# Another order of TensorE's last steps in an attention stage: the last score transposes ahead of two value products, and each output transpose one place later

## The edit

TensorE's list after the last projection piece is reordered; no instruction is added or taken away, and no other engine's list changes. The transposes of the last unit (NU - 1 = 31) go ahead of the value products of head pairs 0 and 1. `turn(0)` goes ahead of `far_values(2)`, and `turn(1)` ahead of `far_values(3)`.

```diff
                         attend(v)
+            transposes(NU - 1)
             far_values(0)
             far_values(1)
-            transposes(NU - 1)
+            turn(0)
             far_values(2)
-            turn(0)
+            turn(1)
             far_values(3)
-            turn(1)
             turn(2)
             pe.wait_ge(lo_ok, NP)
             for u in range(3):
```

## What the kernel has to compute

```python
def dilated_attention(xn, k_sh, v_sh, w_q, w_o):
    q = (xn @ w_q).reshape(bsz, seq, N_DIL_GROUPS, DIL_HEADS, DIL_HEAD_DIM)
    for gi, (window, dilation) in enumerate(DIL_PATTERNS):   # (128,1) (512,4) (2048,16)
        o, lse = dilated_window_group(q[:, :, gi], k_sh[:, :, gi], v_sh[:, :, gi], window, dilation)
        outs.append(o); lses.append(lse)
    alpha = jax.nn.softmax(jnp.stack(lses, axis=0), axis=0)
    o = jnp.sum(alpha[..., None] * jnp.stack(outs, axis=0), axis=0)
    return o.reshape(bsz, seq, ATTN_OUT_WIDTH).astype(xn.dtype) @ w_o
```

## Baseline

| | |
|---|---|
| median of 3 runs | 1427.88 us (1426.88 to 1429.41) |
| the profiled execution | 1429.41 us, span 1427.7 us |
| TensorE (PE) busy | 1323.8 us, 93% of the span |
| VectorE (DVE) busy | 1037.3 us, 73% |
| ScalarE (ACT) busy | 855.8 us, 60% |
| GpSimd (POOL) busy | 339.0 us, 24% |
| mean granted clock of TensorE | 0.973 of full speed |
| DMA | 295.90 MB, mean 207 GB/s |

### One profiled run, no edit

The page is one execution under the profiler, slowest core; times in us unless marked ns, Lnnn a source line. Parts: engine busy times, 40 slices in busy tenths (PEclk is TensorE's granted clock), DMA queues, the critical chain, the costliest instruction groups (busy, mean ns, idle before and its releaser), DMA issues. The chain is left out here.

```text
span 1427.7 us, 28414 instructions
## 1 busy us (share of the span) xinstructions
PE 1323.8 (93%) x10965; PEld 1045.1 (73%) x10965; DVE 1037.3 (73%) x1397; ACT 855.8 (60%) x1308; POOL 339.0 (24%) x397
## 2 busy tenths in 40 slices
PE   6999989888899899999996999999988999999995
PEld 3687767767655788888774787878876888888773
DVE  6856756575733899999897427766456899999996
ACT  8645734455422588888883444445465588888882
POOL 2202024557600222223311100001120122233310
PEclk9999999999998999999998999999999999999998
DMA  6331301312561799999994432111133799999984
GB/s 197 118 118 59 119 16 28 84 33 73 185 265 52 253 385 382 388 378 382 381 352 150 139 93 89 60 60 60 61 147 118 247 397 392 385 384 374 378 325 184
DMA packets 159669, 295.90 MB, mean 207 GB/s; under 512 B 16989, under 2 KB 32477, under 8 KB 159568
## 3 DMA queue, kind: packets, MB, share of 16 engines
q1 hardware_dynamic: 150416, 278.21, 54.1%
q0 software_dynamic: 8928, 16.22, 3.0%
q10 hardware_dynamic: 224, 0.07, 0.0%
HBM read 280.35 MB, written 30.41 MB: 218 GB/s over the span
## 5 line engine op out<-in xcount | busy, mean ns | idle before, releaser
L1735 DVE TENSOR_TENSOR moe_wlo<-kept_raw,moe_whi 128x2048 fp32r<-128x2048 f32 x162 | 370.4, 2290 | 42.2 <-ACT moe_whi L1731 37.7
L1731 ACT ACTIVATE moe_whi<-kept_raw 128x2048 fp32r<-128x2048 f32 x192 | 365.5, 1919 | 45.6 <-DMA kept_raw<-in_moe_w_down_dram 17.7
L1742 PE MATMUL all_bank<-moe_whi,moe_xhi 128*128 128x512 f32 x512 | 204.0, 398 | 1.1 <-DVE moe_xlo L1791 1.1
L1743 PE MATMUL all_bank<-moe_wlo,moe_xhi 128*128 128x512 f32 x512 | 199.7, 390 | 0.0
L1744 PE MATMUL all_bank<-moe_whi,moe_xlo 128*128 128x512 f32 x512 | 199.7, 390 | 0.0
L1742 PEld LDWEIGHTS all_bank<-moe_whi,moe_xhi 128*128 128x128 f32 x512 | 96.1, 188 | 23.1 <-DVE moe_xlo L1791 1.5
L1744 PEld LDWEIGHTS all_bank<-moe_whi,moe_xlo 128*128 128x128 f32 x512 | 96.2, 188 | 20.6
L1743 PEld LDWEIGHTS all_bank<-moe_wlo,moe_xhi 128*128 128x128 f32 x512 | 96.3, 188 | 18.7
L1742 PE MATMUL all_bank<-moe_whi,moe_hhi 128*128 128x512 f32 x256 | 101.9, 398 | 4.0 <-issue 2.6
L2399 DVE SCALAR_TENSOR_TENSOR attn_wlo<-attn_xhat,all_par,attn_whi 128x512 fp32r<-128x512 f32 x64 | 43.8, 747 | 79.2 <-ACT attn_whi L2382 79.2
L1743 PE MATMUL all_bank<-moe_wlo,moe_hhi 128*128 128x512 f32 x256 | 101.1, 395 | 0.0
(11 more groups left out here) (461 smaller groups left out, 2865.6 us busy)
## 6 DMA issues: line engine op xcount, KB each, us to landing
kept_raw<-in_moe_w_gate_dram SPq DMA_DIRECT2D x64, 1024.0 KB, 11.6
kept_raw<-in_moe_w_up_dram SPq DMA_DIRECT2D x64, 1024.0 KB, 12.4
kept_raw<-in_moe_w_down_dram SPq DMA_DIRECT2D x64, 1024.0 KB, 11.4
attn_xhat<-in_w_kv_dram SPq DMA_DIRECT2D x10, 1024.0 KB, 5.0
attn_xhat<-in_attn_w_q_dram SPq DMA_DIRECT2D x6, 1024.0 KB, 4.9
all_h<-in_rwkv_w_k_dram SPq DMA_DIRECT2D x4, 1024.0 KB, 9.9
all_h<-in_rwkv_w_v_dram SPq DMA_DIRECT2D x4, 1024.0 KB, 5.0
all_h<-in_rwkv_w_r_dram SPq DMA_DIRECT2D x4, 1024.0 KB, 5.0
```

The lines of the kernel that those rows point to most:

```text
L1731: nc.scalar.activation(whi[slot % SPLITS][:, :], raw[slot % 6][:, :], ACT.Copy).then_inc(m["hi_ok"], 1)
L1735: nc.vector.tensor_tensor(wlo[slot % SPLITS][:, :], raw[slot % 6][:, :], whi[slot % SPLITS][:, :].bitcast(fp32), ALU.subtract).then_inc(m[ ...
L1742: nc.tensor.matmul(bank[b][:, :], hi[:, k0 + k, :], wh[:, k, :], start=begin and k == 0, stop=False)
L1743: nc.tensor.matmul(bank[b][:, :], hi[:, k0 + k, :], wl[:, k, :], start=False, stop=False)
```

## Forecast, written ahead of the run

TensorE and its feeding chain were taken to bound attention's end: 1054.38 + 3 x 0.49 + 4 x 1.76 = 1062.9, against 1062.0; 1427.9 + 0.9 = 1428.8 us, 8 times in 10 between 1426.9 and 1430.6.

## Timing with the edit

The kernel now needs 0.68% more time.

The changed kernel takes 1436.28 us (median of 10 runs, 1431.53 to 1444.05), the kernel before 1426.42 us (10 runs, 1424.36 to 1429.41). The ratio is 1.0068, with a 95% interval of 1.0052 to 1.0084: slower by about 9.7 us. I had forecast 1428.8 us, within 0.2%.

What follows compares the result with a forecast made beforehand.

Steps and rivals of the forecast that it cites:

- the idle stretch: End of attention: TensorE idle from about 1051.86 for 2.5 us, until the last unit's probabilities are ready at 1054.38.
- the price of the order alone: Third output transpose, end of attention: starts at 1062.9 instead of 1062.0, 0.9 us later, reaching the program's end whole.
- The list of durations: TensorE work from 1054.38 to the third output transpose: 3 x 0.49 us of transposes plus 4 x 1.76 us of value products.
- the durations behind the gap: After TensorE's wait: 0.49 us per block of four transposes, 1.76 us per pair of heads of value products.
- the rival: The hole lowers TensorE's clock to 0.78 for ten microseconds: 2.8 us more, 1431.6 us; slower in all had chance 0.11.
- the output transposes: End of attention: with the first output transpose before the third value product, VectorE no longer limits the third (1.83 us wait).

## Review

### Why the prediction was wrong: the clock was read as a mean, and taken for a side risk

**The main cause.** The last unit's transposes of the probabilities, put ahead of the first value products, leave TensorE idle for 2.57 us while ScalarE makes the probabilities. About 1.0 us into that wait its granted clock falls from 2.4 to 1.2 GHz (1.00 to 0.50), and it stays there for 20.48 us, through all these value products, three of the four output transposes and the first 2.3 us of the output product. The stage, from the transposes of the unit before the last to the first transposes of the normalised output, takes 40.62 us instead of 30.91. With the same order and filler matmuls in the gap the clock stayed at full speed and the kernel took 1425.49 us, ratio 0.9992 (0.9971 to 1.0013) to the kernel before. With the old order and only the gap added it fell in the same way and the kernel took 1437.94 us, ratio 1.0085 (1.0056 to 1.0115). This gap is both needed and enough. The share of the half clock in the 9.71 us of the stage is 40.62 - 31.59 (gap filled) = 9.03 us; half of the 18.92 us that TensorE was busy at 0.50 is 9.46.

**Right: the idle stretch.** The forecast was 2.5 us of idle time ahead of the last unit's transposes; the trace shows 2.57.

**Right: the price of the order alone.** The list of durations, with most of the gap given back where the old order waited 1.83 us for VectorE, gave 0.9 us. With the gap filled, the stage took 31.59 us against 30.91, 0.68 more. The third output transpose, the point up to which the list was added, started 11.59 us into the stage and without a wait, against 10.80 before.

**Wrong: the durations behind the gap.** The sum of the prediction took 1.76 us for the value products of each pair of heads and 0.49 us for each block of four transposes, durations at full clock, and applied them behind the new idle stretch as they were. In the changed kernel a pair takes (1062.17 - 1055.45) / 2 = 3.36 us, at a granted clock of 0.50. This is the step that failed.

**Mis-sized: the rival.** The prediction named the clock as the strongest way to slower, but priced it at 2.8 us: ten microseconds of work at 0.78. The ten microseconds were near, as the 18.92 us at 0.50 are 9.46 us of work at full clock; the clock was not. The 0.78 was the mean of a six-microsecond stretch of the expert stage, and no level of the clock; at 0.50 the same sum gives 10 x (1/0.50 - 1) = 10.0 us. The kernel before, asked in shorter stretches, shows it (length, busy us of PE, PEld, DVE, ACT, POOL, granted clock, DMA share, GB/s):

```profile
1096.00:1098.00 2.00, 0.40 (x3) 0.32 (x3) 0.28 (x2) 0.31 (x1) 0.25 (x1) 0.82 0.00 0
1098.00:1100.00 2.00, 2.00 (x10) 2.00 (x11) 1.73 (x10) 1.99 (x3) 0.70 (x1) 0.50 0.46 116
1100.00:1102.00 2.00, 2.00 (x16) 1.92 (x14) 1.73 (x9) 2.00 (x2) 0.00 (x0) 0.82 1.04 382
```

```profile
1097.80 4.31 PE L2222 MATMUL all_bank<-all_ident 128*128 128x128 f32 x24 [1.60 <-PEq L219]
```

There the clock fell to 0.50 inside a wait of 1.60 us of TensorE, so the kernel before already held a row that shows a short wait doing it. It also held a wait as long as the planned gap: 2.52 us, where the first unit of attention begins. The clock stood at 1.00 in the wait, fell about 0.6 us after TensorE had begun again, and was back at about 865.2:

```profile
861.18 0.46 PE L2861 MATMUL all_bank<-all_chmask 128*128 128x128 f32 x2 [2.52 <-issue]
```

```profile
858.66:861.18 2.52, 0.00 (x1) 0.03 (x1) 2.38 (x4) 0.00 (x0) 0.00 (x0) 1.00 0.47 181
861.50:861.75 0.25, 0.25 (x4) 0.18 (x4) 0.07 (x1) 0.00 (x0) 0.00 (x0) 1.00 0.00 0
861.75:862.00 0.25, 0.25 (x3) 0.17 (x5) 0.22 (x1) 0.00 (x0) 0.00 (x0) 0.56 0.00 0
862.00:864.00 2.00, 2.00 (x9) 1.18 (x6) 0.70 (x2) 0.00 (x0) 0.00 (x0) 0.50 0.00 0
865.00:865.25 0.25, 0.25 (x2) 0.19 (x1) 0.00 (x0) 0.25 (x1) 0.00 (x0) 0.61 0.00 0
865.50:866.00 0.50, 0.50 (x4) 0.41 (x3) 0.00 (x0) 0.50 (x4) 0.00 (x0) 1.00 0.00 0
```

So the chance of 0.11 for slower in all was too small: in the trace before, waits of 1.60 and 2.52 us had a fall in or just behind them and one of 1.83 us had none, and a gap of 2.5 us should have weighed at least evenly.

The Trainium skill, "TensorE: Matmul & The Clock Gate", section "What's actually happening", says that the throttled clock is the default and that activity releases it, with 1.2 and 2.4 GHz as the two states one sees. The traces agree on the states: the stretches free of a change read 0.50 or 1.00. On the release they show that activity was not always enough, as 18.92 us of TensorE busy without a break passed at 0.50. Its section "Terms" prices a throttled time at that time x (1 - K/N), K/N being the share of the clock that is passed on. An estimate by that page for the 20.48 us here is 10.2 us; the measurement is 9.03, and 1.56 of those microseconds TensorE was idle anyway.

**Why the low clock lasted so long.** In the changed kernel the clock rose at 1073.46, 2.3 us after the output product's 512-column matmuls had begun at 1071.20. In the kernel with only the gap added it rose at about 1071.4, 2.4 us after they began at 1069.04. With twelve such matmuls added right behind the gap it rose at about 1058.8, 5.0 us after the first, and the value products then ran at full clock, as they do before; the kernel took 1430.52 us in spite of the added work (ratio 1.002, 0.9998 to 1.0042). So the length of the low clock depends on what TensorE does behind the gap and is no fixed time. Which property of the work decides is not shown, and it is not simply 512 columns: in the expert stage of the kernel before the clock rose at about 1100.7, after 2.9 us in which TensorE did nothing but transposes of 128 columns (the row at 1097.80). The value products and transposes that passed at 0.50 behind the gap did not lower a clock that was high.

**Right, with no gain behind it: the output transposes.** Moving them forward takes the 1.83 us wait for VectorE away, the prediction said. Moved alone, they leave two waits of 0.85 and 0.77 us instead of one, the third output transpose starts at 1061.98 instead of 1062.00, and the kernel took 1426.45 us (ratio 1.0009, 0.9987 to 1.0031). With the last unit's transposes moved too and the gap filled, this wait is gone, and that pays for most of the gap.

**Open.** Which property of a wait decides whether the clock falls is not settled, and its length alone does not: 1.83, 0.84 and 0.85 us left it at 1.00, while 1.60 us in the expert stage and 2.57 us, in each of the three kernels that were profiled with it, took it down, 1.0 to 1.5 us after TensorE's last matmul, and after 2.52 us it fell only when TensorE was at work again. That the changed kernel's runs spread more (1431.53 to 1444.05) than those of before in the same comparison (1424.36 to 1429.41) fits a low clock of varying length, but only one execution's stretches were read.

### What to carry to other kernels

Before you move work of TensorE ahead of something that is not ready, ask how long TensorE will stand idle and what work follows: the new order with its gap filled cost under 1 us in the stage, and the half clock behind the gap 9. Where such a gap threatens, leave ready work in it. With the first pair of heads' products (1.76 us) left in the gap the clock stayed at 1.00 and the kernel took 1422.65 us, ratio 0.9985 (0.9963 to 1.0007), and filler matmuls that compute nothing of use kept it as well. Read the granted clock in stretches short enough to show its two levels, since a mean of 0.78 is no level.

### What the runs showed of the hardware that was not expected

- The clock stayed at 0.50 for 18.92 us in which TensorE was busy without a break, with value products of 64 columns and transposes of 128 and in the last 2.3 us with 512-column matmuls, while the same work ran at 1.00 where the clock was high when it began.
- It fell within an idle stretch, about 1.0 us after TensorE's last matmul in the changed kernel, 1.3 us with only the gap added, and 1.5 us in the kernel with the twelve added matmuls. Behind a wait of 2.52 us in the kernel before it fell about 0.6 us after TensorE had begun again.
- It was back 2.3, 2.4 and 5.0 us after 512-column matmuls began, and in the expert stage 2.9 us after a row of 128-column transposes began.
